# Two PSUM banks per slab in the feed-forward matmuls of a hybrid decoder layer

### What is the reference?

```python
D_MODEL, D_FF = 2048, 5632

def rmsnorm(x, g):
    xf = x.astype(F32)
    y = xf * lax.rsqrt(jnp.mean(xf * xf, axis=-1, keepdims=True) + EPS)
    return (y * g.astype(F32)).astype(x.dtype)

def half_ffn(h, g, w_in, w_out):
    u = rmsnorm(h, g) @ w_in              # 2048 -> 2 x 5632
    a, b = jnp.split(u, 2, axis=-1)
    return h + 0.5 * ((jax.nn.silu(a) * b) @ w_out)   # 5632 -> 2048
...
    hp = half_ffn(hp, ffn1_norm[l], ffn1_w_in[l], ffn1_w_out[l])
    ...                                   # projections, attention, merge
    hp = half_ffn(hp, ffn2_norm[l], ffn2_w_in[l], ffn2_w_out[l])
```

### What was edited?

`two_banks` takes the place of `slab` in both networks. Even contraction tiles add up in bank `b`, odd ones in bank `2 + b`. The order within two tiles is hi by hi of both, then hi by lo of both, and the lo by hi matmuls alternate between the banks. VectorE takes both banks out: in the `w_in` slabs with `both_banks` (three operations where there was one), in the `w_out` slabs with a second add onto `hT`. The number of matmuls and their shapes stay as they are.

```diff
+            def both_banks(dst, b, n, T):
+                dve.tensor_tensor(dst[:, 0:T], bank[b][:, 0:T], rstd[:, 0:T], ALU.mult).then_inc(even_done, 1)
+                dve.tensor_tensor(odd_part[:, 0:T], bank[2 + b][:, 0:T], rstd[:, 0:T], ALU.mult).then_inc(odd_done, 1)
+                dve.wait_ge(even_done, n)
+                dve.wait_ge(odd_done, n)
+                dve.tensor_tensor(dst[:, 0:T], dst[:, 0:T], odd_part[:, 0:T], ALU.add).then_inc(bank_free, 1)
...
                         dve.wait_ge(slab_done, 2 * half + 1)
-                        dve.tensor_tensor(a_n[:, 0:T], bank[0][:, 0:T], rstd[:, 0:T], ALU.mult).then_inc(bank_free, 1)
+                        both_banks(a_n, 0, 2 * f + 1, T)
...
                         dve.wait_ge(slab_done, 2 * half + 2)
-                        dve.tensor_tensor(b_n[:, 0:T], bank[1][:, 0:T], rstd[:, 0:T], ALU.mult).then_inc(bank_free, 1)
+                        both_banks(b_n, 1, 2 * f + 2, T)
...
                             dve.wait_ge(slab_done, n + 1)
-
+                            dve.scalar_tensor_tensor(hT[:, m, 0:T], bank[2 + b][:, 0:T], 0.5, hT[:, m, 0:T],
+                                                     ALU.mult, ALU.add).then_inc(half_done, 1)
+                            dve.wait_ge(half_done, KD * (f0 // FC + c) + 2 * i + b + 1)
                             dve.scalar_tensor_tensor(hT[:, m, 0:T], bank[b][:, 0:T], 0.5, hT[:, m, 0:T],
                                                      ALU.mult, ALU.add).then_inc(bank_free, 1)
...
+            def two_banks(half, b, kt, x, T, ready=None, first=False):
+                n = 2 * half + b
+                out = (bank[b][:, 0:T], bank[2 + b][:, 0:T])
+                if not first:
+                    pe.wait_ge(bank_free, n - 1)
+                pe.wait_ge(hi_split, n + 1)
+                for k in range(0, kt, 2):
+                    pair = range(k, min(k + 2, kt))
+                    for j in pair:
+                        if ready is not None:
+                            ready(j)
+                    for part in range(2):
+                        for j in pair:
+                            pe.matmul(out[j % 2], w_hi[:, b, j * P:(j + 1) * P], x[part][:, j, 0:T],
+                                      start=(j < 2 and part == 0), stop=False)
+                pe.wait_ge(lo_split, n + 1)
+                for j in range(kt):
+                    last = pe.matmul(out[j % 2], w_lo[:, b, j * P:(j + 1) * P], x[0][:, j, 0:T], start=False, stop=(j >= kt - 2))
+                last.then_inc(slab_done, 1)
```

More of the change, by code:

```diff
@@ L129, in build_layer @@
         acc2, sq2 = act_a, b_n
+        odd_part = at(TA * 8, TA)
         ga_raw = at(3060, GA_COLS)
@@ L194, in build_layer @@
         sumsq_done, std_done, rstd_done = sem("sumsq_done"), sem("std_done"), sem("rstd_done")
+        odd_done, even_done, half_done = sem("odd_done"), sem("even_done"), sem("half_done")
         sig_done, acta_done, s_done, shi_done, slo_done = (
@@ L1376, in ffn @@
                     if c == 0:
-                        slab(h0, 0, KD, x, T, ready=tiles_of_norm(r), first=half0 == 0)
+                        two_banks(h0, 0, KD, x, T, ready=tiles_of_norm(r), first=half0 == 0)
                         if r:
                             sum_squares(r, T)
-                        slab(h0, 1, KD, x, T, first=half0 == 0)
+                        two_banks(h0, 1, KD, x, T, first=half0 == 0)
                         if not r:
@@ L1385, in ffn @@
                         for b in range(2):
-                            slab(h0 + i, b, KD, x, T)
+                            two_banks(h0 + i, b, KD, x, T)
                     h1 = h0 + FC
-                    slab(h1, 0, FC, s, T, ready=lambda k: pe.wait_ge(slo_done, f0 + c * FC + k + 1))
-                    slab(h1, 1, FC, s, T)
+                    two_banks(h1, 0, FC, s, T, ready=lambda k: pe.wait_ge(slo_done, f0 + c * FC + k + 1))
+                    two_banks(h1, 1, FC, s, T)
                     with pe.Fori(1, KD // 2) as i:
                         for b in range(2):
-                            slab(h1 + i, b, FC, s, T)
+                            two_banks(h1 + i, b, FC, s, T)
             x = (x_hi, x_lo)
```

### What does the profiler show before the change?

One profiled execution on the slowest core, in us unless ns is written; L12 is line 12 of the kernel. 1 busy time (PEld: TensorE's weight loads), 2 busy tenths in 40 slices (PEclk: granted clock), 3 DMA queues, 4 the chain that ended last, 5 costly groups with the idle time before them and its releaser, 6 DMA issues.

```text
span 2545.1 us, 47205 instructions
## 1 busy us (share of the span) xinstructions
PE 2457.1 (97%) x19106; PEld 2387.9 (94%) x19106; DVE 1370.0 (54%) x1567; ACT 985.8 (39%) x1036; POOL 183.1 (7%) x198
## 2 busy tenths in 40 slices
PE   7999999999999999975999999999999999999997
PEld 6999999999999998874888898999999999999997
DVE  6554554555556545531556456565555555555554
ACT  4333333333333344441555453344333333333332
POOL 2000000000005100011000012021000000000015
PEclk9999999999999999985998899999999999999998
DMA  5445445445444443351221354555545555545444
GB/s 179 178 152 180 175 155 180 172 158 179 171 171 159 171 165 116 118 131 58 68 81 66 133 207 154 179 179 176 176 168 191 180 168 195 181 162 197 177 169 138
DMA packets 70901, 401.78 MB, mean 158 GB/s; under 512 B 12498, under 2 KB 15218, under 8 KB 35488
## 3 DMA queue, kind: packets, MB, share of 16 engines
q1 hardware_dynamic: 62960, 386.86, 43.9%
q0 software_dynamic: 7872, 13.94, 2.0%
HBM read 391.43 MB, written 9.27 MB: 157 GB/s over the span
## 4 chain that ended last, share of the span: by engine, by line
PE 89%; issue 5%; DVE 3%; POOL 1%; ACT 1%; DMA 0%; DVEq 0%; SPq 0%; POOLq 0%; ACTq 0%
PE bank L1343 28%; PE bank L1349 28%; PE bank L1344 27%; PE bank L386 1%; PE bank L407 1%; PE bank L425 1%; DVE w_lo L948 1%; ACT w_hi L625 1%; DVE x_lo L953 0%; PE bank L1457 0%; PE bank L423 0%; PE bank L370 0%; PE bank L1515 0%; POOL scratch L603 0%; PE bank L1564 0%
## 5 line engine op out<-in xcount | busy, mean ns | idle before, releaser
L625 ACT ACTIVATE w_hi<-raw 128x2048 fp32r<-128x2048 f32 (+1 forms) x404 | 705.4, 1746 | 1248.7 <-PE bank L1349 1210.7
L948 DVE TENSOR_TENSOR w_lo<-raw,w_hi 128x2048 fp32r<-128x2048 f32 (+1 forms) x404 | 844.7, 2091 | 464.3 <-ACT w_hi L625 464.3
L1343 PE MATMUL bank<-x_hi,w_hi 128*128 128x264 f32 (+1 forms) x3456 | 908.1, 296 | 16.7 <-DVE x_lo L953 11.7
L1344 PE MATMUL bank<-x_lo,w_hi 128*128 128x264 f32 (+1 forms) x3456 | 889.6, 290 | 0.0
L1343 PEld LDWEIGHTS bank<-x_hi,w_hi 128*128 128x128 f32 x3456 | 659.2, 191 | 40.8 <-issue 19.6
L1344 PEld LDWEIGHTS bank<-x_lo,w_hi 128*128 128x128 f32 x3456 | 659.5, 191 | 0.0
L1343 PE MATMUL bank<-y_hi,w_hi 128*128 128x264 f32 (+1 forms) x2368 | 598.2, 288 | 6.1 <-DVE y_lo L1246 5.6
L1344 PE MATMUL bank<-y_lo,w_hi 128*128 128x264 f32 (+1 forms) x2368 | 596.7, 287 | 0.0
L1349 PE MATMUL bank<-x_hi,w_lo 128*128 128x264 f32 (+1 forms) x3456 | 493.0, 292 | 0.0
L1349 PEld LDWEIGHTS bank<-x_hi,w_lo 128*128 128x128 f32 x3456 | 457.2, 191 | 3.9 <-issue 2.3
L1343 PEld LDWEIGHTS bank<-y_hi,w_hi 128*128 128x128 f32 x2368 | 447.2, 189 | 7.5 <-DVE y_lo L1246 6.9
(11 more groups left out here) (247 smaller groups left out, 1255.8 us busy)
## 6 DMA issues: line engine op xcount, KB each, us to landing
raw<-in_w_in SPq DMA_DIRECT2D x176, 1024.0 KB, 4.8
raw<-in_w_out SPq DMA_DIRECT2D x128, 704.0 KB, 4.0
raw<-in_w_proj SPq DMA_DIRECT2D x52, 1024.0 KB, 4.8
raw<-in_w_merge SPq DMA_DIRECT2D x32, 1024.0 KB, 4.8
raw<-in_w_o SPq DMA_DIRECT2D x16, 1024.0 KB, 4.8
scratch<-in_state_in POOLq DMA_DIRECT2D x8, 512.0 KB, 5.4
out_state_s<-scratch POOLq DMA_DIRECT2D x8, 512.0 KB, 5.4
hT<-in_xT SPq DMA_DIRECT2D x4, 560.0 KB, 7.4
```

The costliest lines, as they stand in the source:

```text
L625: act.activation(w_hi[:, b, 0:kt * P], raw[:, b, 0:kt * P], ACT.Copy).then_inc(hi_split, 1)
L948: dve.tensor_tensor(w_lo[:, b, 0:kt * P], raw[:, b, 0:kt * P], w_hi[:, b, 0:kt * P].bitcast(F32), ALU.subtract).then_inc(lo_split, 1)
L1343: pe.matmul(out, w, x[0][:, k, 0:T], start=(k == ks[0]), stop=False)
L1344: pe.matmul(out, w, x[1][:, k, 0:T], start=False, stop=False)
```

### How long did it take before?

| | before |
|---|---|
| median of three runs | 2543.26 us (2542.37 to 2546.8) |
| span of the profiled execution | 2545.1 us |
| TensorE matmul busy | 2457.1 us, 97%, 19106 matmuls |
| VectorE busy | 1370.0 us, 54% |
| ScalarE busy | 985.8 us, 39% |
| chain that ended last, share of TensorE | 89% |

### What did the forecast say?

The prediction took TensorE to bound the kernel where the change acts, with VectorE mostly having time to spare. No gain and losses of 4, 1.9 and 0.9 us summed to about 7 us: 2550 us, range 2543 to 2560 us.

### Faster or slower?

New time over old: 1.0029, so close to no change.

The kernel became slower: 2551.1 us after (median of 20 runs, 2546.39 to 2558.76) beside 2543.07 us before (20 runs, 2536.63 to 2551.79), a ratio of 1.0029 with a 95% interval of 1.0019 to 1.0038, that is 5 to 10 us. The prediction was 2550 us.

The account below looks back on a forecast made before the run.

Parts of the forecast that it names:

- No gain from the alternation: Matmuls of both networks: some 12 ns of each are fixed, nothing ties them to the bank, so alternation gains nothing.
- The strongest rival: Networks' 12672 matmuls: 12 ns is the same-bank price; 140 us gained, near 2410 us; chance of over 0.2% faster 0.18.
- a change of weights: Matmuls of both networks: as good a reason for the fixed 12 ns as the bank; one weight load per matmul stays.
- The first `w_out` slab of a chunk: Eleventh tile after a chunk's last `w_in` slab: 0.95 us more against 0.5 us spare, some 0.45 us waiting, eight chunks, 4 us.
- The first slab of each network: TensorE's two waits for the first slab of a network: each grows by 0.95 us, 1.9 us.
- The ends of the networks: End of each network: one more add of 0.45 us on the path, 0.9 us.

### Why was the prediction right?

The change slowed the kernel by 0.29% (0.19 to 0.38%), from 2543.07 to 2551.1 us, and the main cause is VectorE's longer way out of the banks at the places where TensorE waits for it. With that longer way alone, all matmuls in one bank, the kernel took 2550.7 us beside 2542.03 us; with the alternation alone, where VectorE took out the even bank in one operation and left the odd tiles' half out, it took 2542.39 us beside 2542.03 us. The prediction said 2550 us, from four steps.

**No gain from the alternation: right.** The forecast was that the distance between matmuls, 129 ns at 280 columns and 122 ns at 264, has a fixed part of about 12 ns that nothing tied to the bank. After the change the distance is 128 and 122 ns. The strongest rival, in which the 12 ns were the price of adding to the same bank again and the kernel would have ended near 2410 us, is refuted by these two numbers. The slabs of `w_in` did get shorter by 6 to 11 ns each (135.94 to 135.80 us and 128.59 to 128.34 us for 22 slabs), 1.6 us in the whole kernel, of which the other `w_out` slabs gave 0.4 us back; the kernel with the alternation alone shows the same times for `w_in`, and the one with the longer way out alone doesn't. The first slab of the kernel lost 0.5 us by the new order. The prediction had named a change of weights as an equally good reason for the fixed part; with weights of half the width the load of one fell from 189 to 134 ns and the distance stayed at 129 ns at 280 columns and fell by 1 ns at 264, so the width of the load is hardly a reason either; a price for each change of weights, whatever its width, was not tested.

**The first `w_out` slab of a chunk: right, a little low.** The forecast was that two more VectorE steps, 0.95 us, would use up 0.5 us of spare time and leave some 0.45 us of waiting in each of eight chunks, 4 us. The way out became 0.91 us longer, and the slab grew from 4.26 to 4.84 us and from 4.02 to 4.64 us: 4.8 us. In the first chunk the eleventh tile started some 0.48 us late, as forecast, and the matmul behind it followed after 0.24 us instead of 0.13; that restart was left out of the forecast. With one bank for the last `w_in` slab of each chunk alone, the slabs went back to 4.27 and 4.03 us and the kernel to 2545.29 us.

**The first slab of each network: a little high.** The forecast was 0.95 us more for each of the two waits, 1.9 us; together they grew from 3.8 to 5.2 us, 1.4 us. VectorE's way there became 0.91 us longer, too, and in the second network the wait grew by as much, from 0.35 to 1.24 us. In the first network it grew by 0.6 us, from 3.40 to 4.00 us: TensorE came to it 0.5 us later, after the kernel's first two slabs had taken 22.50 instead of 21.92 us, while VectorE, busy with weights until 34.2 us in both kernels, began its part only 0.2 us later.

**The ends of the networks: too low.** The forecast was one more add of 0.45 us at each end, 0.9 us. The exit of the first network grew from 12.95 to 14.02 us, as two things wait there for VectorE one after the other, the last input tile and the first small product; the end of the second grew by 0.5 us, and by 0.1 us behind it. Together 1.7 us.

So the mechanism was right, and the sizes were less so: the terms missed by up to 0.8 us each, on both sides, and the gain of some 1 us in the slabs was not forecast at all. That 2550 us came out within 1.1 us of the median is in part luck, because these errors cancel.

### What carries over to other kernels?

Extra work on an engine that is 54% busy is not free or dear by that share: 201 us more of it cost some 7 us, and the places can be listed beforehand as the ones where the bottleneck's input is made in a chain of dependent steps, each with its spare time read from the timeline. Where a change splits an accumulation, keep the unsplit form for the slab whose result the bottleneck needs next: that one exception gave back 4.4 of 7.3 us in the traces here (spans without the mixing stage), and about half of the cost by the runs. And before the cost of one matmul is put down to a bank, read the fixed part from two widths and look for a row that ties it to the bank; here none did.

### What did the runs show of the hardware?

In these traces the fixed part of a matmul shows at the high clock only. The first fence is a window of the kernel after: its bounds, its length, TensorE's busy time and matmuls, and then the granted clock, 0.50, that is 1.2 GHz. The stretch follows the 4.0 us for which TensorE waited for the first slab of the network. The second fence is TensorE's timeline in it.

```profile
38.80:42.10 3.30, 3.30 (x16) 0.50 0.00 0
```

```profile
39.08 0.67 PE L1383 MATMUL bank<-x_hi,w_hi 128*128 128x280 f32 x2
...
41.41 0.67 PE L1383 MATMUL bank<-x_lo,w_hi 128*128 128x280 f32 x2
```

From 39.08 to 41.41 are 10 matmuls of 280 columns in 2.33 us, 233 ns each, which is 280 columns at 1.2 GHz with nothing added. In the kernel before, 17 matmuls of 264 columns at a granted clock of 0.50 took 3.74 us (931.52 to 935.26), 220 ns each, which is 264 columns at 1.2 GHz. At a granted clock of 1.00, 280 columns would take 117 ns at 2.4 GHz, and 128 ns are measured. The Trainium skill, "TensorE: Matmul & The Clock Gate", section "Wait — 56ns, not 53.3ns?", describes the same pattern, no fixed part at the low clock and one at the high clock. It gives about 2.5 ns for it; the trace here, with these split float32 operands, shows 12 ns, and the measurement decides.

The first two slabs of the kernel took 21.8 to 22.9 us in the six profiles, and two things move them. One is the order of the matmuls: with two banks a pair of tiles starts only when both of its tiles are there, and TensorE waits six times for `x_lo`, the low part of the input tiles, instead of twice (the first row is before, the second after):

```profile
PE bank L1343 <- DVE x_lo L953: 11.7, 2, 10.3
```

```profile
PE bank L1383 <- DVE x_lo L955: 14.6, 6, 10.2
```

The lo by hi matmuls of the first slab began 13.1 to 13.2 us after its first matmul in the three kernels with one bank and 13.8 us after it in the three with two. So of the 0.6 us by which these two slabs grew from before to after the change (21.92 to 22.50 us), some 0.5 us come with the alternation. The other is the moment at which the distance of matmuls falls from 233 to 128 ns, the step between the two levels of the clock: 24.6 us before, 25.1 us after, and from 23.7 us (the alternation alone) to 26.0 us (the longer way out alone) in the others, in no order with the number of banks. The column of the granted clock reads 1.00 from the start of the kernel, so this step shows in the distance alone. The step hides the 0.5 us in the whole time of these slabs, which was 22.0 us with the alternation alone and 22.7 us with one bank and the longer way out.
